# A fused pair of transformer blocks on eight cores: the first tile's z from unsplit fp32 operands, and a new order of the first projections

## What was changed

Tile 0's z is eight matmuls on x with its gain and on the landed weights, both unsplit fp32 (`project_raw`), in place of 24 on halves. TensorE's order becomes z of tile 0, z of tile 1, v of tile 0, v of tile 1, latents of tile 0, gate logits of tile 0. Block 3 lands in the place where its low half is written, and no longer waits for block 0's stage. The transposed x of tile 1 is loaded ahead of the token rows of tile 0 and of block 2. ScalarE and VectorE split block 0, then x of tile 1, then block 1, then blocks 2 and 3; ScalarE scales v of tile 0 after tile 0's latents.

```diff
+        w_fourth = at("w_fourth", [P, BW], 56 + 3 * 8)
...
             if b < B_UP2:
-                return b % STAGES, b // STAGES + 1
+                n = b % STAGES
+                return n, b // STAGES + 1 - (n == 0 and b > 3)
...
         def stage(b, width):
+            if b == 3:
+                return w_fourth[:, 0:width]
...
         def z_filled(j):
+            if j < 2:
+                return j + 1
...
         def v_filled(j):
+            if j < 2:
+                return j + 3
...
             def load(b):
+                if b == 3:
+                    sp.dma_start(w_fourth[:, :], t["w_stream"][b]).then_inc(fourth_landed, 16)
+                    return
...
             def load_xT(j):
                 if j >= 2:
                     sp.wait_ge(s["x_lo_done"], j - 1)
+                if j == 2:
+                    sp.wait_ge(s["prefix_filled"], 1)
...
             load(1)
+            load_xT(1)
             load_x(0)
             load(2)
-            load_xT(1)
             load(3)
             load_x(1)
...
+            def project_raw(n):
+
+                pe.wait_ge(s["x_gained"], 1)
+                for b in range(2):
+                    landed(pe, B_Z + b)
+                    for x in range(4):
+                        k = 4 * b + x
+                        mm = pe.matmul(ps[:, 0, 0:n], xg[:, 0, k, :], stage(B_Z + b, BW)[:, x * HALF:x * HALF + n],
+                                       start=(k == 0), stop=(k == DT - 1))
+                mm.then_inc(s["prefix_filled"], 1)
+
             def project(j, b0, n, bank):
                 for i in range(2):
                     b = b0 + i
-                    if j == 0:
+                    if j == (1 if b0 == B_Z else 0):
                         pe.wait_ge(s["w_lo_done"], b + 1)
...
                 if j < TILES:
-                    pe.wait_ge(s["x_lo_done"], j + 1)
                     if j >= 2:
                         pe.wait_ge(s["z_made"], j - 1)
-                    project(j, B_Z, Z_END, 0)
+                    if j == 0:
+                        project_raw(Z_END)
+                    else:
+                        pe.wait_ge(s["x_lo_done"], j + 1)
+                        project(j, B_Z, Z_END, 0)
...
+                if j == 1:
+                    project_values(0)
+                    project_values(1)
                 if j:
                     latents_turn(j - 1)
                 if j - 2 >= 1:
                     suffix(j - 2)
                 if j < TILES:
-                    if j != TILES - 2:
+                    if j not in (0, 1, TILES - 2):
                         project_values(j)
...
             split_x(0)
-            weights_to(2)
-            x_root(0)
-            weights_to(3)
+            weights_to(1)
...
                 if j + 1 < TILES:
                     split_x(j + 1)
                     if j == 0:
+                        weights_to(2)
+                        x_root(0)
                         weights_to(4)
                     x_root(j + 1)
...
-                if j < TILES and j != TILES - 2:
+                if j == 1:
+                    values(0)
+                if j < TILES and j not in (0, TILES - 2):
                     values(j)
...
             split_x(0)
-            weights_to(3)
+            weights_to(1)
```

More of the change, by code:

```diff
@@ L215, in build @@
         row_landed = [sem(f"row_landed{i}") for i in range(2)]
+        fourth_landed = sem("fourth_landed")
         def stage_no(b):
             if b < B_UP2:
-                return b % STAGES, b // STAGES + 1
+                n = b % STAGES
+                return n, b // STAGES + 1 - (n == 0 and b > 3)
             use, place = divmod(b - B_UP2, STAGES + LATE_STAGES)
-            return (STAGES + place, use + 1) if place < LATE_STAGES else (place - LATE_STAGES, B_UP2 // STAGES + use + 1)
+            n = place - LATE_STAGES
+            return (STAGES + place, use + 1) if place < LATE_STAGES else (n, B_UP2 // STAGES + use + 1 - (n == 0))
         assert B_UP2 % STAGES == 0
         def stage(b, width):
+            if b == 3:
+                return w_fourth[:, 0:width]
             n = stage_no(b)[0]
@@ L230, in landed @@
         def landed(eng, b):
+            if b == 3:
+                eng.wait_ge(fourth_landed, 16)
+                return
             n, use = stage_no(b)
```

## The computation

```python
n = rms_norm(h, attn_norm[i])
z = n @ w_in[i]
gq, gk, gv, g_low, g_r, c_q, c_kv, k_r = split_cols(z, IN_SPLITS)
...
log_a = jax.nn.log_sigmoid((g_low @ gla_gate_w2[i] + gla_gate_b[i]).astype(jnp.float32)) / GLA_TAU
o_g = gla_chunked(q_g, k_g, v_g, log_a)
...
kv = (rms_norm(c_kv, mla_kv_norm[i]) @ mla_w_ukv[i]).reshape(B, S, MLA_HEADS, MLA_NOPE + MLA_V)
```

## Baseline

| | before |
|---|---|
| median of 3 runs | 752.58 us |
| profiled execution: its time / span | 749.39 us / 747.6 us |
| spans of the 8 cores | 739.1 to 747.6 us |
| TensorE busy with matmuls | 667.2 us (89%) |
| VectorE busy | 461.3 us (62%) |
| ScalarE busy | 391.3 us (52%) |
| moved by DMA | 125.60 MB, mean 168 GB/s |
| mean granted TensorE clock, slowest core | 0.974 |

### Its profile

How to read it: one execution, slowest core, us unless ns; L and a number is a source line. 1 busy time by engine, 2 the same in 40 slices (tenths; PEclk the granted TensorE clock), 3 DMA queues, 4 the chain that set the end, 5 groups by cost and what they waited for, 6 DMA issues and landing times.

```text
span 747.6 us, 8407 instructions; the slowest of 8 cores (739.1 to 747.6 us)
## 1 busy us (share of the span) xinstructions
PE 667.2 (89%) x3282; PEld 541.3 (72%) x3282; DVE 461.3 (62%) x554; ACT 391.3 (52%) x535; POOL 28.2 (4%) x40
## 2 busy tenths in 40 slices
PE   1899999958779999999999999998898787699895
PEld 1688778746557778788888888877686675588784
DVE  3733323879858653566575464436866967699775
ACT  4565345454647342456455443326644774687763
POOL 2321000010000000000000000000100000000000
PEclk9999999998989999999999999999999999799998
DMA  8633502620004202364644195634579669699991
GB/s 241 219 114 102 181 0 99 197 60 1 0 1 159 68 1 85 112 212 173 221 170 169 60 299 185 244 112 169 152 234 312 232 230 305 228 316 338 323 352 48
DMA packets 19735, 125.60 MB, mean 168 GB/s; under 512 B 2385, under 2 KB 2546, under 8 KB 6378
## 3 DMA queue, kind: packets, MB, share of 16 engines
q1 hardware_dynamic: 17712, 117.33, 46.0%
q0 software_dynamic: 1984, 7.74, 4.0%
HBM read 124.54 MB, written 0.52 MB: 167 GB/s over the span
## 4 chain that ended last, share of the span: by engine, by line
PE 67%; DVE 14%; DMA 9%; ACT 6%; issue 3%; POOL 0%; SPq 0%; DVEq 0%; ACTq 0%
PE ps L460 18%; PE ps L461 17%; PE ps L462 17%; DMA w_stage<-in_w_stream 7%; DVE w_lo L1306 6%; PE ps L765 3%; PE ps L741 3%; PE ps L523 2%; DMA sinks<-in_sinks 2%; ACT w_hi L933 2%; PE ps L752 2%; DVE aT_lo L1570 1%; DMA lmask<-in_lmask 1%; PE ps L722 1%; PE ps L577 1%
## 5 line engine op out<-in xcount | busy, mean ns | idle before, releaser
L1306 DVE TENSOR_TENSOR w_lo<-w_stage,w_hi 128x2048 fp32r<-128x2048 f32 (+1 forms) x90 | 204.7, 2289 | 88.4 <-ACT w_hi L933 87.4
L933 ACT ACTIVATE w_hi<-w_stage 128x2048 fp32r<-128x2048 f32 (+1 forms) x90 | 170.3, 1901 | 96.2 <-PE ps L462 47.9
L460 PE MATMUL ps<-w_hi,aT_hi 128*128 128x512 f32 (+1 forms) x344 | 137.3, 399 | 14.7 <-DVE aT_lo L1570 9.9
L461 PE MATMUL ps<-w_lo,aT_hi 128*128 128x512 f32 (+1 forms) x344 | 134.6, 391 | 0.0
L462 PE MATMUL ps<-w_hi,aT_lo 128*128 128x512 f32 (+1 forms) x344 | 134.1, 390 | 0.0
L460 PEld LDWEIGHTS ps<-w_hi,aT_hi 128*128 128x128 f32 x344 | 65.7, 191 | 31.8 <-DVE aT_lo L1570 11.7
L460 PE MATMUL ps<-w_hi,xT_hi 128*128 128x512 f32 (+1 forms) x160 | 64.5, 403 | 19.2 <-DVE w_lo L1306 19.2
L460 PE MATMUL ps<-w_hi,hT_hi 128*128 128x512 f32 x192 | 75.4, 393 | 2.2 <-DVE w_lo L1306 2.0
L462 PEld LDWEIGHTS ps<-w_hi,aT_lo 128*128 128x128 f32 x344 | 65.9, 192 | 13.7
L461 PEld LDWEIGHTS ps<-w_lo,aT_hi 128*128 128x128 f32 x344 | 65.9, 191 | 12.3
L462 PE MATMUL ps<-w_hi,hT_lo 128*128 128x512 f32 x192 | 74.8, 389 | 0.0
(11 more groups left out here) (341 smaller groups left out, 884.5 us busy)
## 6 DMA issues: line engine op xcount, KB each, us to landing
w_stage<-in_w_stream SPq DMA_DIRECT2D x88, 1024.0 KB, 6.2
w_stage_late<-in_w_stream SPq DMA_DIRECT2D x14, 1024.0 KB, 10.0
xg<-in_xT SPq DMA_DIRECT2D x8, 512.0 KB, 5.8
x_tok<-in_x_tok SPq DMA_DIRECT2D x6, 512.0 KB, 6.6
h<-in_x_tok SPq DMA_DIRECT2D x2, 512.0 KB, 12.7
row<-in_row_ple POOLq DMA_DIRECT2D x1, 1024.0 KB, 7.0
row<-in_row_b_gates POOLq DMA_DIRECT2D x1, 1024.0 KB, 14.2
w_stage<-in_w_stream SPq DMA_DIRECT2D x1, 768.0 KB, 7.0
```

The source lines that it names most:

```text
L460: pe.matmul(out, x_hi, wh, start=first, stop=False)
L461: pe.matmul(out, x_hi, wl, start=False, stop=False)
L933: act.activation(w_hi[:, b % SLOTS, 0:width], stage(b, width), ACT.Copy).then_inc(s["w_hi_done"], 1)
L1306: v.tensor_tensor(w_lo[:, b % SLOTS, 0:width], stage(b, width), w_hi[:, b % SLOTS, 0:width].bitcast(F32), ALU.subtract).then_inc(s["w_lo_d ...
```

## A guess before measuring

The kernel first waits for data, then TensorE bounds it. Tile 0's gate logits at 41 instead of 43.76 us gain 2.5 to 3 us, nearly all lasting: from near 750.5 to 747.8 us, range 743.5 to 752.

## Measured

Change in run time: -0.5%.

The changed kernel took 746.41 us (median of 5 runs, 745.93 to 746.80) against 750.51 us of the kernel before on the same chip (now the median of 5 runs): a ratio of 0.995, 95% interval 0.9932 to 0.9967, or about 4.1 us.

The account below looks back on a forecast made before the run.

Parts of the forecast that it names:

- The step that failed: Tile 0's z, freed of low halves, ends about 19 us, letting tile 1's z (4.7 us) precede block 2's low half.
- The early load: Transposed x of tile 1, queued 0.5 MB earlier after block 1, lands near 16.4 us instead of 21.93.
- The mis-sized term: Latents of tile 0 turn after both v and logits wait for ScalarE's copy; logits at 41 us instead of 43.76.
- Block 3's low half: Comes at 29 to 31 us; half of tile 0's v and tile 1's v then remain, about 8.2 us.
- The slow case: New gaps hold TensorE's lower clock through both v, 24 matmuls about 0.2 us longer twice over: about 755 us.
- That nearly all of it would last: Nearly all of the 2.5 to 3 us gain at the start lasts, since later loads wait for progress, not time.

## Afterwards

### Why the prediction was right in time, and wrong in what earns it

**The time.** The forecast was 747.8 us with a range of 743.5 to 752; 746.41 us was measured, a gain of 4.1 us where 2.5 to 3 were expected.

**The main cause is the order, not the plain fp32.** With z of both tiles ahead of v of both, and x of tile 1 loaded early and split ahead of v's weights, TensorE has 24 matmuls to run while VectorE makes the low halves of those weights. The kernel before with that order alone (of TensorE, the loads and the splits), its z split as ever and block 3 in its old stage, ran at 0.992 of the time (interval 0.9867 to 0.9973), against 0.995 (0.9932 to 0.9967) for the whole change, and its gate logits of tile 0 start at 38.60 us (mean of the cores), against 43.08 before and 39.08 with the whole change. The plain z with block 3's new place alone ran at 1.0005 (0.9981 to 1.0030). The whole change with tile 0's z split again, block 3's new place kept, ran at 0.991 (0.9854 to 0.9967), its logits at 39.18 us. So the plain z and block 3's new place have no gain that the runs can see; whether they cost the order a few tenths of a microsecond is not settled, as the three means of the logits lie within 0.6 us. Which part of the order would earn something by itself, such as the early load with TensorE's old order, no run shows.

**The step that failed** is the one that credited the plain z: "the change removes the wait for the low halves", z of tile 0 ends near 19 us, and "so" z of tile 1 fits in before block 2's low half. The times were near (10.33 to 18.48 us for z of tile 0, v from 27.68), the reason was not. Z of tile 1 can't start before its own x is gained and split, at 21.3 us on the slowest core; split z of tile 0, with the order alone, ended at 22.1 us anyway. Where the 4 us of the plain z go is seen from the means of the eight cores (the waits are those in TensorE's rows between its first matmul and the logits; the rest of that stretch goes to its matmuls):

| mean of the 8 cores, us | before | order alone | whole change |
|---|---|---|---|
| first matmul starts | 14.67 | 14.32 | 10.04 |
| TensorE waits | 3.87 | 0.99 | 3.43 |
| its matmuls take | 24.54 | 23.29 | 25.60 |
| gate logits of tile 0 start | 43.08 | 38.60 | 39.08 |

The whole change starts 4.3 us ahead of the order alone and loses a little more than that again. Longer waits take 2.4 us of it, most for x of tile 1 (in the mean 2.25 us against 0.39, on the slowest core 2.83 against 0.21). Slower matmuls take 2.3 us: on the slowest core z of tile 0 took 8.15 us unsplit against 7.62 split, and after the wait z of tile 1 ran at a granted clock of 0.66 (a mix of 1.2 and 2.4 GHz), where the order alone kept 1.00.

That the time came out near is partly luck. By the forecast's own numbers a split z of tile 0, ending at 22.6 us, and 4.7 us for z of tile 1 reach 27.3 us, and it had block 2's low half at 27 us in any case: the same sum stands with or without the plain z.

**The early load was rightly put on the path.** The gain of tile 1's x was forecast after a landing near 16.4 us; GpSimd began it at 17.02. With that load put back behind block 2 in the changed kernel, z of tile 1 started at 25.44 us and the logits at 45.35 (mean of cores 4 to 7), 2.1 us later than before the change: blocks 1 to 3 are split behind x of tile 1 there and all wait for it.

**What the gain consists of.** From the kernel before to the order alone the logits come 4.48 us sooner (the table above): 2.88 us are shorter waits, 1.25 us faster matmuls, and 0.35 us a first matmul that starts sooner, for which no run shows a cause. In the kernel before, v of tile 0 waited 3.45 us on the slowest core (2.6 to 4.6 on the others) for the low half of block 2, and of the matmuls after the wait nine ran up to 0.43 us apart instead of 0.23, about 1.6 us more. With the order alone no stretch from 20 to 30 us is slow on any core; of its 0.99 us of waits, 0.6 are for the latents. The stretch from 25 to 30 us on the slowest core, before and with the order alone (the last three columns are granted clock, DMA share and GB/s):

```profile
25.00:30.00 5.00, 3.97 (x11) 3.10 (x12) 4.96 (x5) 3.44 (x6) 1.00 (x1) 0.67 0.82 262
...
25.00:30.00 5.00, 5.00 (x25) 4.43 (x24) 4.96 (x4) 3.33 (x8) 2.09 (x1) 1.00 0.93 317
```

**The mis-sized term** is what is given back because the latents of tile 0 now turn only after both v. The forecast had v ending at 38 to 39.5 us and the logits at 41; v ended at 38.58 and the logits began at 39.56. TensorE waited only 0.61 us for ScalarE's copy, since VectorE had z of tile 1 out of the way by then (37.68 us).

**Block 3's low half**, forecast for 29 to 31 us, came at 29.84. Its subtract was not slowed (2.29 us from 27.55), though GpSimd worked on tile 2's x from 28.66; it was GpSimd that took 2.93 us for 1.89. Tile 3's gain then stretched a step of VectorE on the angles from 0.29 to 1.88 us, ahead of nothing that TensorE waited for. The Trainium skill, "SBUF — State Buffer", section "SBUF: two separate sides", says that VectorE, in an instruction with two SBUF inputs, and GpSimd, in one that reads SBUF, share a pair of ports, which the one that starts first holds for its whole instruction. The traces agree: the same subtract takes 2.29 us alone, and 3.65 or 3.98 where GpSimd's gain had started before it, and the same gain takes 1.89 alone and 3.71 where the subtract had.

**The slow case.** The forecast named one way to lose time: the lower clock through v of both tiles. Its sum does not come out: 48 matmuls each 0.2 us longer are 9.6 us, which on 747.8 us give some 757 us and not 755. The lower clock did come, but to z of tile 1 and on five of the eight cores, about 1.5 us on the slowest.

**That nearly all of it would last** held: the median span of each die fell by 3.6 and 3.3 us, the logits came 4.0 us earlier, the runs 4.1 us.

### What to carry to other kernels

When an engine waits for an operand at the start, look first for work whose operands are, or could be, ready in that time; moving one load and giving two pieces of work and their splits another order was worth here all that the larger rewrite was. Making a step finish sooner is worth only what the next step in line can use: read what that next step waits for, its input's landing and split, before paying for the speed. And once an operand is split ahead of others in an engine's queue, its load must come early, or everything behind it is late.

### What the runs showed of the hardware

- Eight plain fp32 matmuls of 432 columns are 16 records of the trace: the first six took 0.73 us each (10.33 to 14.69 us), the other ten 0.38 (14.69 to 18.48), nearly a factor of two, though the profile's rows give a granted clock of 1.00 from 0 to 20 us. At the faster rate one such matmul is 0.76 us, against 0.59 for the three split ones that it replaces (0.195 to 0.2 us apart).
- A wait between matmuls can cost more than itself. In the changed kernel a single wait of 2.83 us was followed by z at half speed (0.36 us apart for nine matmuls), some 1.5 us more. With the plain z in the old order, a wait of 7.16 us was followed by a granted clock of 0.50 for the next 5 us. With the order alone, after 0.21 us, it did not fall. The length of the wait alone does not tell: after 2.17 us on one core of the changed kernel the clock was 0.83 from 20 to 30 us, and after 2.61 us on one core of the kernel before it stayed at 1.00.
